# Norming and turning x tile by tile inside group A's order instead of in a stage of its own

## The chip, the cores and the metric

The kernel runs on one core of one Trainium2 chip. The metric is device microseconds for one launch, the median of several runs; the time before is 3104.64 us, the median of 3 runs (3101.61 to 3105.65).

## What is computed

Two layers of an encoder over 1024 prompt rows (8 tiles of 128 rows) and 8 x 16 sample rows (tile 8, the ninth). The change touches the head of a layer alone:

```python
def rms_norm(x, g):
    y = x * rsqrt(mean(x * x, -1) + EPS)
    return y * g
z = split_columns(rms_norm(x, w['g_in']) @ w['w_in'])   # x: (rows, 1024)
y_a = chunk_band_attention(a_q, a_k, a_v, ..., w['a_rel_bias'])
y_b = latent_attention(...)
y_c = indexed_sparse_attention(..., k_sel)              # the 256 best keys by an indexer
y_d = forgetting_attention(...)
mix = concat([y_a * silu(a_g), y_b * silu(b_g), y_c * silu(c_g), y_d * silu(d_g)], -1)
x = x + mix @ w['w_out']
x = x + sigmoid(rms_norm(x, w['g_ple']) @ w['w_ple_gate']) * (p @ w['w_ple_proj'])
```

All of it is float32.

## The kernel before

Each layer has three stages, each a block of the program; between blocks all engines meet and POOL clears the semaphores (`clear_sems`, L640 to L643).

**Stage one** (L718 to L849) brings all nine tiles of x into `xn_t`, normed, multiplied by g_in and turned so that the 1024 columns lie on partitions. Per tile t: SP loads `xt` (L732, four buffers); ACT squares it and sums the rows (`square`, L787); POOL makes 1/root (L766, L770); DVE scales the tile (L823, into one of two buffers `xn`); PE turns it, 8 transposes of 128x128 in two banks of `tb` (L846); ACT copies the first bank out, four copies with the scale g_in (L798), DVE the second, four multiplications (L814). ACT squares tile t+1 before it copies tile t. SP loads x tiles 0 to 3, then w_in's first chunk (`load_chunk`, two halves of 1024 KB), x tiles 4 to 8, the tables and the second chunk. The block ends when all that has landed but the second chunk and the bias (L753, L754) and DVE has scaled the gains (L833).

**Stage two** (L852 to L1659) does the four mixers in the order A, B, D, C. `schedule()` (L169) writes one list of steps, and every engine walks the same list in order and does its part of each step, so that a step that one engine reaches late holds all that stands behind it there. The steps that matter here, with (g, t) for group and tile: `proj` multiplies a tile of `xn_t` with a piece of w_in in the bank `pj` (`project`, L1011; ACT copies it out, `evac`, L1190); `iproj`, `tix`, `isplit`, `isc` make the indexer's scores (L1020, L1123, L1627, L1147; ACT applies relu at L1342, DVE adds up at L1489); `pick` takes the best keys (DVE, L1393 and L1396); `tqk`, `sc`, `sm`, `ex`, `tp`, `pv`, `back`, `forth`, `y` are the attention of a tile: turn q and k, scores, row maximum (DVE), exponential (ACT), turn the probabilities, times the values, and back. In A the steps of `proj` of the next tile stand between those of the attention of the present one. What PE turns, and the scores of `isc`, go through the two banks of `tb` in strict turn: `turn_bank` (L992) waits until the second last user of the banks has been copied out (`t_free`), always by ACT. The steps of `indexing()` are spread among A's by `spread_index` (L182).

**Stage three** (L1662 to L2207) does the sample rows' attention, the output projection and the gate.

```python
                    def turn_bank(key):
                        n = t_use[key]
                        if n > 2:
                            pe.wait_ge(t_free, n - 2)
                        return tb[:, (n - 1) % 2, :]
```

Of the kernel before, what the change touches and what calls it, by code (L numbers as in the profile page):

```python
# [20 lines left out]
ALU = mybir.AluOpType  # L21
ACT = mybir.ActivationFunctionType
F32 = mybir.dt.float32
# [8 lines left out]
NT = 9  # L32
# [26 lines left out]
GROUPS = [A, B, D, C]  # L59
STEPS = [(g, t) for g in GROUPS for t in range(TP)]  # L60
# [108 lines left out]
def schedule():  # L169
# [179 lines left out]
    return done  # L349
# [97 lines left out]
def count_uses(order):  # L447

    ordinal, kinds, pj, tb, ob = {}, {}, {}, {}, {}
    for key in order:  # L450
        st = key[0]
        kinds[st] = kinds.get(st, 0) + 1
        ordinal[key] = kinds[st]
        if st in ("proj", "iproj", "upq", "upk", "pj_past"):
            pj[key] = len(pj) + 1
        if st in ("tlat", "tqk", "tix", "isc", "tq", "tk", "tcum", "tp8", "t_past"):
            tb[key] = len(tb) + 1
        if st in ("turn_m", "turn_x"):
# [24 lines left out]
def build(nc, ins, outs, scratch):  # L483
    with ExitStack() as ctx:
# [155 lines left out]
        def clear_sems(used=None):  # L640
            for s in used or all_sems:
# [8 lines left out]
        w_second, band_loaded, g_loaded, x_turned = (sem("w_second"), sem("band_loaded"), sem("g_loaded"),  # L650
                                                      sem("x_turned"))
        band_masked, bias_loaded = sem("band_masked"), sem("bias_loaded")
        x_loaded = [sem(f"x_loaded{i}") for i in range(4)]
# [36 lines left out]
        of_first = x_loaded + [x_squared, x_rstd, x_normed, gains_scaled, pool_step, vec_loaded, w_first, g_loaded,  # L690
                               x_turned, t_full, t_free]
# [7 lines left out]
            s for s in all_sems if s not in (*of_first, *of_last, *weights_ahead, *w_loaded, s_load, s_id)] + [  # L699
            s for s in of_last if s in (t_full, t_free, pool_step, dve_step, pj_full, pj_free, o_free, s_full, row_max,  # L700
# [15 lines left out]
        for layer in range(DEPTH):  # L716

            with ExitStack() as mem, nc.Block() as block:  # L718
                def s1(name, shape, dt=F32):
                    return mem.enter_context(nc.sbuf_tensor(f"{name}_{layer}", shape, dt))  # L720
                XS = 4
                xt = s1("xt", [P, XS, DM])
                xn = s1("xn", [P, 2, DM])
                sqj = s1("sqj", [P, DM])
                st1 = s1("st1", [P, 2 * NT])

                @block.sync
                def _(sp):
                    def load(t):
                        if t >= XS:  # L730
                            sp.wait_ge(x_normed, t - XS + 1)
                        sp.dma_start(xt[:, t % XS, :], layer_x(layer, t)).then_inc(x_loaded[t % XS], 16)  # L732
# [8 lines left out]
                    sp.dma_start(gains[:, :, :], lay(ins["g_qk"], layer).unsqueeze(0)  # L741
                                 .to_broadcast([P, 8, HD])).then_inc(vec_loaded, 16)
                    load_chunk(sp, layer, 1, w_second)
                    sp.dma_start(band, lay(ins["bias_p"], layer)).then_inc(band_loaded, 16)
                    for dst, src in ((g_ple_c, "g_ple"), (g_cq_c, "g_cq")):
                        sp.dma_start(dst[:, :], lay(ins[src], layer)).then_inc(vec_loaded, 16)
                    sp.dma_start(g_ckv[:, :], ins["g_ckv"][bass.ds(layer, 1), :]
                                 .to_broadcast([P, CKV])).then_inc(vec_loaded, 16)
                    sp.dma_start(g_rope[:, :, :], lay(ins["g_rope"], layer).unsqueeze(0)
                                 .to_broadcast([P, 2, RR])).then_inc(vec_loaded, 16)  # L750
                    sp.dma_start(b_f[:, :], ins["b_f"][bass.ds(layer, 1), :]
                                 .to_broadcast([P, H])).then_inc(vec_loaded, 16)
                    sp.wait_ge(w_first, 2 * 16)  # L753
                    sp.wait_ge(vec_loaded, 6 * 16)  # L754

                @block.gpsimd
                def _(pool):
                    counts = {}

                    def own(s):  # L760
                        counts[s.name] = counts.get(s.name, 0) + 1
                        pool.wait_ge(s, counts[s.name])

                    for t in range(NT):
                        pool.wait_ge(x_squared, t + 1)
                        pool.tensor_scalar(st1[:, NT + t:NT + t + 1], st1[:, t:t + 1], EPS, None,  # L766
                                           ALU.add).then_inc(pool_step, 1)
                        own(pool_step)
                        pool.wait_ge(pool_step, t + 1)
                        pool.tensor_tensor(st1[:, NT + t:NT + t + 1], st1[:, NT + t:NT + t + 1],  # L770
                                           half[:, 0:1], ALU.pow).then_inc(x_rstd, 1)
                        own(x_rstd)

                @block.scalar
                def _(act):
                    counts = {}

                    def own(s):
                        counts[s.name] = counts.get(s.name, 0) + 1
                        act.wait_ge(s, counts[s.name])  # L780

                    def square(t):
                        act.wait_ge(x_loaded[t % XS], 16 * (t // XS + 1))
                        if t:
                            act.wait_ge(x_squared, t)

                        act.activation(sqj[:, :], xt[:, t % XS, :], ACT.Square, scale=DM ** -0.5,  # L787
                                       accum_out=st1[:, t:t + 1]).then_inc(x_squared, 1)
                        own(x_squared)
                    square(0)  # L790
                    for t in range(NT):
                        if t + 1 < NT:
                            square(t + 1)
                        if t == 0:
                            act.wait_ge(g_loaded, 16)
                        act.wait_ge(t_full, 2 * t + 1)
                        for k in range(4):
                            a = act.activation(xn_t[:, k, t * P:(t + 1) * P], tb[:, 0, k * P:(k + 1) * P], ACT.Copy,  # L798
                                               scale=g_in_c[:, k:k + 1])
                        a.then_inc(t_free, 1)  # L800
                        own(t_free)

                @block.vector
                def _(dve):
                    counts = {}

                    def own(s):
                        counts[s.name] = counts.get(s.name, 0) + 1
                        dve.wait_ge(s, counts[s.name])

                    def second_half(t):
                        dve.wait_ge(t_full, 2 * t + 2)
                        for k in range(4, 8):
                            x = dve.tensor_scalar(xn_t[:, k, t * P:(t + 1) * P], tb[:, 1, (k - 4) * P:(k - 3) * P],  # L814
                                                  g_in_c[:, k:k + 1], None, ALU.mult)
                        x.then_inc(x_turned, 1)
                        own(x_turned)

                    for t in range(NT):
                        dve.wait_ge(x_rstd, t + 1)  # L820
                        if t >= 2:
                            dve.wait_ge(t_full, 2 * (t - 1))
                        dve.tensor_scalar(xn[:, t % 2, :], xt[:, t % XS, :], st1[:, NT + t:NT + t + 1], None,  # L823
                                          ALU.mult).then_inc(x_normed, 1)
                        own(x_normed)
                        if t == 0:
                            dve.wait_ge(g_loaded, 16)
                        else:
                            second_half(t - 1)
                    second_half(NT - 1)  # L830
# [1477 lines left out]
```

## Time and profile before

| | |
|---|---|
| median of 3 runs | 3104.64 us |
| profiled execution | 3102.18 us, of which span 3100.4 us |
| PE busy | 2590.0 us (84%) |
| DVE busy | 1610.7 us (52%) |
| ACT busy | 1091.9 us (35%) |
| POOL busy | 462.3 us (15%) |
| mean granted clock of PE | 0.929 of full speed |
| layer 0, stage one | 6.1 to 45.0 us |
| layer 0, group A of stage two | 45.0 to about 330 us |
| layer 1, stage one | 1551.3 to 1589.4 us |

The profile is of one execution. Busy shares are means over stages with different limits, so the stages are read one by one. A row of the timeline gives the start and the length in us, the engine, the line, the operation with output<-input by the program's names, shapes, the count, and in brackets how long the engine had been idle and what ended that. PE shows each float32 matmul as two records (x16 for a projection of 8 matmuls); PEld is the load of weights, beside PE.

### The profile page before, as it was taken

What the parts mean: (1) busy time and instruction counts of PE and PEld (TensorE: products, weight loads), DVE (VectorE), ACT (ScalarE), POOL (GpSimd) and SP (SyncE); (2) the same over time, 40 slices, a digit from 0 to 9 for tenths busy, and PEclk for the clock granted to TensorE, in tenths of its full rate; (3) what the DMA queues carried; (4) which work ended last, traced back from release to release, by engine and by line L of the source; (5) the groups of instructions that cost most, each with busy time, mean ns of one, the idle gap of its engine ahead of it and who ended that gap; (6) DMA issues with size and microseconds to landing.
All of it is one profiled execution on the core that took longest, in us unless ns stands there. A gap on an engine that the chain in (4) does not pass through costs nothing. (4 is left out here: it accounts for less than half of the span.)

```text
span 3100.4 us, 34968 instructions
## 1 busy us (share of the span) xinstructions
PE 2590.0 (84%) x11330; PEld 1480.5 (48%) x11330; DVE 1610.7 (52%) x3420; ACT 1091.9 (35%) x2781; POOL 462.3 (15%) x955
## 2 busy tenths in 40 slices
PE   6788788888877888999867887888888788889998
PEld 3344455565555544444333444555655555444443
DVE  2567477765687313352125674777656873233521
ACT  3334345454543513211133343454445435132111
POOL 1210122220011112210011101222200111122100
PEclk9899999999998988999978999999999989889999
DMA  5001000100010241112040010001000102411120
GB/s 171 3 8 43 25 6 9 61 14 15 13 45 10 78 165 53 57 59 85 21 165 3 11 40 25 8 8 61 14 15 13 45 9 78 165 55 55 59 85 21
DMA packets 106637, 145.22 MB, mean 47 GB/s; under 512 B 27608, under 2 KB 85848, under 8 KB 104152
## 3 DMA queue, kind: packets, MB, share of 16 engines
q1 hardware_dynamic: 106456, 142.99, 14.0%
q8 instruction: 92, 1.51, 0.2%
q14 instruction: 89, 0.73, 0.1%
HBM read 113.81 MB, written 28.23 MB: 46 GB/s over the span
## 5 line engine op out<-in xcount | busy, mean ns | idle before, releaser
L1020 PE MATMUL pj<-w_buf,xn_t 128*128 128x512 f32 (+5 forms) x2880 | 982.5, 495 | 38.2 <-ACT sq L1211 13.5
L1020 PEld LDWEIGHTS pj<-w_buf,xn_t 128*128 128x128 f32 x2880 | 550.6, 196 | 401.7 <-issue 276.3
L1393 DVE MAX8 top<-acc 128x8 f32<-128x512 f32 (+5 forms) x384 | 343.5, 895 | 13.2
L1396 DVE MATCH_REPLACE8 acc<-top,acc 128x512 f32<-128x512 f32 (+5 forms) x384 | 336.3, 876 | 0.0
L1788 PE MATMUL sc<-xn_t,mi_t 128*128 128x512 f32 x576 | 280.3, 634 | 3.5 <-DVE xi L2114 1.8
L1008 PE MATMUL tb<-ident,probs 128*128 128x128 f32 x1104 | 174.0, 282 | 119.7 <-ACT probs L1354 36.6
L1788 PE MATMUL sc<-w_buf,xn_t 128*128 128x512 f32 x576 | 257.6, 593 | 0.0
L1354 ACT ACTIVATE probs<-probs,nmx 128x640 f32<-128x640 f32 (+7 forms) x256 | 193.3, 755 | 142.9 <-DVE nmx L1525 120.9
L1179 ACT ACTIVATE z<-pj 128x512 f32<-128x512 f32 (+2 forms) x180 | 74.2, 412 | 416.9 <-PE pj L1020 218.0
L1042 PE MATMUL sc<-kt,qt 64*128 64x512 f32 (+7 forms) x768 | 208.7, 557 | 10.3 <-ACT kt L1179 10.3
L1179 ACT ACTIVATE pt<-tb 128x512 f32<-128x512 f32 (+3 forms) x384 | 183.4, 478 | 79.5 <-PE tb L1008 69.1
L1008 PEld LDWEIGHTS tb<-ident,probs 128*128 128x128 f32 x1104 | 123.8, 141 | 181.8 <-issue 108.7
L1525 DVE CUSTOM_DVE_ANT_0 probs<-sc,ct 128x640 f32<-128x640 f32 (+7 forms) x136 | 104.7, 770 | 173.4 <-PE sc L1042 145.7
L1489 DVE SCALAR_TENSOR_TENSOR acc<-idxs,iw,acc 128x512 f32<-128x512 f32 (+3 forms) x140 | 92.2, 659 | 192.3 <-ACT idxs L1342 189.9
L1559 POOL TENSOR_SCALAR rstd<-stats 128x8 f32<-128x8 f32 (+3 forms) x90 | 24.5, 272 | 1084.1 <-DVE stats L1403 771.5
L1788 PEld LDWEIGHTS sc<-xn_t,mi_t 128*128 128x128 f32 x576 | 111.5, 202 | 133.6 <-issue 129.0
L1069 PE MATMUL ob<-pt,vv 128*64 128x128 f32 x2208 | 162.7, 295 | 10.5 <-ACT pt L1179 10.3
L1788 PEld LDWEIGHTS sc<-w_buf,xn_t 128*128 128x128 f32 x576 | 107.6, 190 | 127.4 <-issue 127.0
L1069 PEld LDWEIGHTS ob<-pt,vv 128*64 128x64 f32 x2208 | 128.7, 146 | 46.6 <-issue 36.5
L1560 POOL TENSOR_TENSOR rstd<-rstd,half 128x8 f32<-128x8 f32 (+3 forms) x90 | 138.8, 1543 | 7.5
L1008 PE MATMUL tb<-ident,qk 128*128 128x128 f32 x270 | 51.5, 319 | 93.9 <-POOL qk L1604 40.4
L1042 PEld LDWEIGHTS sc<-kt,qt 64*128 64x128 f32 (+1 forms) x768 | 89.9, 210 | 82.5 <-issue 75.9
(265 smaller groups left out, 2857.8 us busy)
## 6 DMA issues: line engine op xcount, KB each, us to landing
w_buf<-in_w_in SPq DMA_DIRECT2D x18, 1024.0 KB, 9.1
out_xs<-xi SPq DMA_DIRECT2D x18, 512.0 KB, 2.9
mix_scratch<-mixt SPq DMA_DIRECT2D x64, 128.0 KB, 1.8
xn_t<-in_w_out SPq DMA_DIRECT2D x2, 4096.0 KB, 14.3
mi<-mix_scratch SPq DMA_DIRECT2D x16, 512.0 KB, 4.3
ct<-in_a_past SPq DMA_DIRECT2D x8, 1024.0 KB, 5.6
w_buf<-in_w_gate SPq DMA_DIRECT2D x4, 2048.0 KB, 13.7
ct<-in_d_past SPq DMA_DIRECT2D x8, 1024.0 KB, 4.8
```

Source lines behind the costliest of these rows:

```text
L1008: m = nc.tensor.transpose(b[0:rows, j * P:j * P + P], src, ident[:, :])
L1020: m = nc.tensor.matmul(pj[:, 0:n], xn_t[:, k, t * P:(t + 1) * P], w[:, k, col:col + n], start=k == 0, stop=k == KC - 1)
L1042: m = nc.tensor.matmul(sc[:, (u + i - h) % 2, k0:k1], l, r, start=True, stop=not (masked and k1 == n))
L1069: m = nc.tensor.matmul(ob[64 * i:64 * i + 64, pair * P:(pair + 1) * P], v_slot(g, lo + k)[:, c0:c0 + HD], pt[:, i, k * P:(k + 1) * P], sta ...
L1179: return act.activation(dst, src, ACT.Copy, **kw)
L1354: act.activation(probs[:, u % 2, 0:n], probs[:, u % 2, 0:n], ACT.Exp, scale=-1.0, bias=nmx[:, u % 2:u % 2 + 1], accum_out=sm[:, u % 8:u % ...
L1393: link(dve.max(top8[:, :], x))
L1396: link(dve.match_replace(x, top8[:, :], x, TAKEN))
L1489: dve.scalar_tensor_tensor(out=acc[:, t % 2, k0:k1], in0=idxs[:, x % 2, 0:k1 - k0], scalar=iw[:, t % 2, i:i + 1], in1=acc[:, t % 2, k0:k1] ...
L1525: dve.tensor_tensor_reduce(dst, src, bias, -1.0, 3.4e38, ALU.add, ALU.min, m).then_inc(row_max, 1)
L1560: return pool.tensor_tensor(rstd[:, lo:hi], rstd[:, lo:hi], half[:, 0:hi - lo], ALU.pow)
L1788: m = nc.tensor.matmul(bank, lhs[:, k, :], w[:, k, j * 512:(j + 1) * 512], start=k == 0, stop=k == nk - 1)
```

## The change

Stage one is taken out. `with_x` puts its work as steps into stage two's list: `xsq` (ACT squares, POOL makes 1/root), `xn` (DVE scales, in place), `xt` (PE turns, ACT copies out both banks) and `xload` (SP loads a tile into the buffer of the tile three before). Three buffers of x lie in `kt`'s second half and in `hold_c`, which A doesn't use. The tiles come in the order 0, 1, 2, 3, 8, 4, 5, 6, 7: 0 and 1 ahead of the first projection, 2 and 3 between it and the first indexer projection, the other five in the midst of A's other tiles. SP loads x 0, the first chunk of w_in, x 1, the gains, the indexer's chunk, x 2, the second chunk and the bias before it walks the list; the tables and weights that B needs come later (`load_rest`). Every projection waits for its tile's `xt`. DVE scales the gains ahead of A's first `nmul`, POOL masks the bias at the end of A's tile 0.

```diff
+XS = 3
-    return done
+    return with_x(done)
+def with_x(keys):
+    passed, uses = 0, {}
+    for i, key in enumerate(keys):
+        if key[0] in ("proj", "iproj"):
+            uses.setdefault(key[2] if key[0] == "proj" else key[1], passed)
+        passed += pe_time(key)
+    tiles = sorted(uses, key=uses.get)
+    marks = []
+    for n, t in enumerate(tiles):
+        marks.append((max(uses[t] - 60, (n - 1) / 10), len(marks), ("xsq", t)))
+        marks.append((max(uses[t] - 40, (n - 1) / 10), len(marks), ("xn", t)))
+        marks.append((max(uses[t] - 20, (n - 1) / 10 if n else -0.1), len(marks), ("xt", t)))
+        if n + XS < NT:
+            marks.append((marks[-1][0], len(marks), ("xload", tiles[n + XS])))
...
-                    load(0)
-                    sp.dma_start(g_in_c[:, :], lay(ins["g_in"], layer)).then_inc(g_loaded, 16)
-                    for t in range(1, XS):
-                        load(t)
-                    load_chunk(sp, layer, 0, w_first)
-                    for t in range(XS, NT):
-                        load(t)
...
-                    def second_half(t):
-                        dve.wait_ge(t_full, 2 * t + 2)
-                        for k in range(4, 8):
-                            x = dve.tensor_scalar(xn_t[:, k, t * P:(t + 1) * P], tb[:, 1, (k - 4) * P:(k - 3) * P],
-                                                  g_in_c[:, k:k + 1], None, ALU.mult)
...
-            clear_sems(of_first)
...
+                def x_tile(t):
+                    return (kt[:, 2, :], kt[:, 3, :], hold_c[:, 0:DM])[(ordinal["xsq", t] - 1) % XS]
...
+                    load_x(sp, tiles[0])
+                    sp.dma_start(g_in_c[:, :], lay(ins["g_in"], layer)).then_inc(g_loaded, 16)
+                    load_chunk(sp, layer, 0, w_first)
+                    load_x(sp, tiles[1])
+                    sp.dma_start(gains[:, :, :], lay(ins["g_qk"], layer).unsqueeze(0)
+                                 .to_broadcast([P, 8, HD])).then_inc(gains_loaded, 16)
                     load_chunk(sp, layer, INDEX_CHUNK, rest_loaded)
...
+                    load_x(sp, tiles[2])
+                    load_chunk(sp, layer, 1, w_second)
+                    sp.dma_start(band, lay(ins["bias_p"], layer)).then_inc(band_loaded, 16)
                     for st, *a in order:
+                        if st == "xload":
+                            (t,) = a
+                            sp.wait_ge(t_full, t_use["xt", tiles[ordinal["xsq", t] - 1 - XS], 1])
+                            load_x(sp, t)
...
                         pj_bank(("proj", g, t, i) if g is not None else ("iproj", t))
+                        pe.wait_ge(t_free, t_use["xt", t, 1])
...
+                        if st == "xt":
+                            (t,) = a
+                            pe.wait_ge(x_normed, ordinal["xsq", t])
+                            for j in range(2):
+                                turn(turn_bank(("xt", t, j)), [x_tile(t)[:, c * P:(c + 1) * P] for c in range(4 * j, 4 * j + 4)])
...
+                        if st == "xsq":
+                            (t,) = a
+                            n = ordinal["xsq", t] - 1
+                            act.wait_ge(x_loaded[n % XS], 16 * (n // XS + 1))
...
+                            act.activation(hold_b[:, 0:DM], x_tile(t), ACT.Square, scale=DM ** -0.5,
+                                           accum_out=st1[:, t:t + 1]).then_inc(x_squared, 1)
+                        elif st == "xt":
+                            (t,) = a
+                            act.wait_ge(g_loaded, 16)
+                            for j in range(2):
+                                b = turned(("xt", t, j))
+                                for c in range(4):
+                                    x = copy(xn_t[:, 4 * j + c, t * P:(t + 1) * P], b[:, c * P:(c + 1) * P],
+                                             scale=g_in_c[:, 4 * j + c:4 * j + c + 1])
+                                x.then_inc(t_free, 1)
...
+                        if st == "xn":
+                            (t,) = a
+                            dve.wait_ge(x_rstd, ordinal["xsq", t])
+                            dve.tensor_scalar(x_tile(t), x_tile(t), st1[:, NT + t:NT + t + 1], None,
+                                              ALU.mult).then_inc(x_normed, 1)
```

How the steps move shows in the order of the instructions on an engine (row number, line, operation, output<-input, shape, count). PE from the beginning of the first layer, before (`xn` is the normed tile of x; `ik4`, `acc` and `ikt` are the indexer's):

```order
0 L837 UNCONDITIONAL_BRANCH
1 L846 MATMUL tb<-ident,xn_0 128x128 x72
2 L718 UNCONDITIONAL_BRANCH
3 L990 UNCONDITIONAL_BRANCH
4 L1020 MATMUL pj<-w_buf,xn_t 128x512 x8
5 L1020 MATMUL pj<-w_buf,xn_t 128x296 x8
6 L1008 MATMUL tb<-ident,ik4_0 128x128
7 L1020 MATMUL pj<-w_buf,xn_t 128x296 x8
```

And in the changed kernel (x tiles 0, 1 and 3 lie in `kt`, tile 2 in `hold_c`):

```order
0 L920 UNCONDITIONAL_BRANCH
1 L938 MATMUL tb<-ident,kt_0 128x128 x16
2 L953 MATMUL pj<-w_buf,xn_t 128x512 x8
3 L938 MATMUL tb<-ident,hold_c 128x128 x8
4 L938 MATMUL tb<-ident,kt_0 128x128 x8
5 L953 MATMUL pj<-w_buf,xn_t 128x296 x8
6 L938 MATMUL tb<-ident,ik4_0 128x128
7 L953 MATMUL pj<-w_buf,xn_t 128x296 x8
```

All 72 transposes stood ahead of the first projection; now 16 do, 16 follow it, and 40 stand further on.

ACT in the midst of A, after the second projection piece of tile 8 (`hold_a`, `z`, `eg` are that piece's values and gate; `iqs` the indexer's turned rows; `pt` the turned probabilities of tile 3), before:

```order
96 L1179 ACTIVATE hold_a<-pj 128x256
97 L1179 ACTIVATE z<-pj 128x256
98 L1187 ACTIVATE eg<-pj 128x256
99 L1179 ACTIVATE iqs<-tb 128x512
100 L1179 ACTIVATE idxs<-tb 64x512
101 L1179 ACTIVATE iqs<-tb 128x512
102 L1179 ACTIVATE acc<-tb 64x512
103 L1179 ACTIVATE pt<-tb 128x512 x2
```

And in the changed kernel:

```order
92 L1118 ACTIVATE hold_a<-pj 128x256
93 L1118 ACTIVATE z<-pj 128x256
94 L1126 ACTIVATE eg<-pj 128x256
95 L1118 ACTIVATE xn_t<-tb,g_in_c 128x128 x8
96 L1181 ACTIVATE hold_b,st_0<-hold_c 128x1024
97 L1118 ACTIVATE iqs<-tb 128x512
98 L1118 ACTIVATE idxs<-tb 64x512
99 L1118 ACTIVATE iqs<-tb 128x512
100 L1118 ACTIVATE acc<-tb 64x512
101 L1118 ACTIVATE pt<-tb 128x512 x2
```

The eight copies of x tile 5 and the square of tile 7 now stand between the gate and the copies that free the banks for the turned probabilities.

PE after the first projection piece of A's tile 5, before (the scores of `isc` read `ikt` and `iqs`):

```order
79 L1020 MATMUL pj<-w_buf,xn_t 128x512 x8
80 L1153 MATMUL tb<-ikt,iqs 128x512
81 L1153 MATMUL tb<-ikt,iqs 128x128
82 L1008 MATMUL tb<-ident,probs 128x128 x5
83 L1042 MATMUL sc<-kt,qt 128x512 x2
```

And in the changed kernel:

```order
82 L953 MATMUL pj<-w_buf,xn_t 128x512 x8
83 L938 MATMUL tb<-ident,kt 128x128 x8
84 L1092 MATMUL tb<-ikt,iqs 128x512
85 L1092 MATMUL tb<-ikt,iqs 128x128
86 L938 MATMUL tb<-ident,probs 128x128 x5
```

The eight transposes of x tile 6 (two uses of the banks) stand ahead of two uses by the indexer and one by the probabilities.

## Rows read from the trace of the kernel before

**Rows 1.** Busy time by stretch: length, then each engine's, granted PE clock, DMA share, GB/s
```profile
6.00:45.00 39.00, 19.71 (x73) 13.07 (x73) 17.50 (x48) 21.92 (x55) 7.21 (x19) 1.00 0.81 272
98.00:330.00 232.00, 199.47 (x797) 104.58 (x798) 155.98 (x358) 88.03 (x210) 27.51 (x33) 0.94 0.08 24
```

**Rows 2.** Timeline of PE: first turn and A's first projections, layers 0 and 1
```profile
12.74 1.97 PE L846 MATMUL tb<-ident,xn 128*128 128x128 f32 x8 [12.74 <-DVE xn L823]
...
44.97 9.63 PE L1020 MATMUL pj<-w_buf,xn_t 128*128 128x512 f32 x16 [5.55 <-PEq L643]
55.86 4.22 PE L1020 MATMUL pj<-w_buf,xn_t 128*128 128x296 f32 x16 [1.27 <-ACT sq L1211]
...
1589.38 8.84 PE L1020 MATMUL pj<-w_buf,xn_t 128*128 128x512 f32 x16 [4.78 <-PEq L643]
1599.49 4.23 PE L1020 MATMUL pj<-w_buf,xn_t 128*128 128x296 f32 x16 [1.27 <-ACT sq L1211]
```

**Rows 3.** Timeline, layer 0: ACT's square, a bank's four copies, a projection's last copy; DVE's scaling
```profile
9.70 1.06 ACT L787 ACTIVATE sqj<-xt 128x1024 f32<-128x1024 f32 x1 [2.29 <-DMA xt<-in_x]
...
14.15 1.14 ACT L798 ACTIVATE xn_t<-tb,g_in_c 128x128 f32<-128x128 f32 x4
...
55.13 0.59 ACT L1211 ACTIVATE sq<-pj 128x512 f32<-128x512 f32 x1
...
11.93 0.75 DVE L823 TENSOR_SCALAR xn<-xt,st 128x1024 f32<-128x1024 f32 x1 [11.93 <-POOL st L770]
```

**Rows 4.** First four x loads, first chunk's halves (issue, landing); layer 1's first x load
```profile
L732 SPq DMA_DIRECT2D xt<-in_x x4: 328/428/433, 6.1 to 7.9; - x4
DMA to landing us min/median/max: 3.5/6.3/7.5
...
L562 SPq DMA_DIRECT2D w_buf<-in_w_in x2: 434/1812/3191, 8.4 to 8.9; - x2
DMA to landing us min/median/max: 10.1/11.3/12.6
...
1551.31 0.34 SPq L732 DMA_DIRECT2D xt<-out_xs  x1
```

**Rows 5.** Timeline, A's tiles 2 and 4: ACT's relu and PE's turn behind a projection
```profile
167.49 1.23 ACT L1342 ACTIVATE idxs<-tb 128x512 f32<-128x512 f32 x2
...
168.23 0.52 PE L1008 MATMUL tb<-ident,probs 128*128 128x128 f32 x3 [1.48 <-ACT idxs L1342]
...
248.42 0.74 PE L1008 MATMUL tb<-ident,probs 128*128 128x128 f32 x5 [1.65 <-ACT idxs L1342]
```

**Rows 6.** Timeline, A's tile 3: PE's eight transposes, ACT's copy, PE's next turn
```profile
207.66 1.04 PE L1008 MATMUL tb<-ident,acc 128*128 128x128 f32 x8
...
208.89 0.60 ACT L1179 ACTIVATE iqs<-tb 128x512 fp32r<-128x512 f32 x1
...
210.23 0.63 PE L1008 MATMUL tb<-ident,probs 128*128 128x128 f32 x4 [0.51 <-ACT idxs L1179]
```

**Rows 7.** Timeline, end of A's tile 1: ACT's three relus, PE's turn of q and k
```profile
150.97 1.90 ACT L1342 ACTIVATE idxs<-tb 128x512 f32<-128x512 f32 x3
...
155.43 0.74 PE L1008 MATMUL tb<-ident,qk 128*128 128x128 f32 x4 [2.00 <-DVE qk L1417]
```

**Rows 8.** PE after an idle stretch, granted clock there, and a projection without one
```profile
233.19 0.66 PE L1008 MATMUL tb<-ident,qk 128*128 128x128 f32 x4 [3.60 <-DVE qk L1417]
...
237.70 8.77 PE L1020 MATMUL pj<-w_buf,xn_t 128*128 128x512 f32 x16
...
250.97 7.03 PE L1020 MATMUL pj<-w_buf,xn_t 128*128 128x512 f32 x16
...
238.00:239.00 1.00, 1.00 (x2) 0.50 0.00 0
```

**Rows 9.** By line: a wait on PE's queue, a semaphore's clearing on POOL's (min/median/max, ns)
```profile
L995 PEldq EVENT_SEMAPHORE  x414: 51/51/51, 75.4 to 2626.1; - x138
L642 POOLq EVENT_SEMAPHORE_RANGE_CLEAR  x216: 44/44/48, 5.7 to 3100.1; - x108
```

More of the change, by code:

```diff
@@ L348, in schedule @@
     assert not behind
-    return done
+    return with_x(done)
[13 more added lines that the diff above has]
+            marks.append((marks[-1][0], len(marks), ("xload", tiles[n + XS])))
+    for n, t in enumerate(tiles):
+        if n >= XS:
+            at = next(m[0] for m in marks if m[2] == ("xload", t))
+            k = next(i for i, m in enumerate(marks) if m[2] == ("xsq", t))
+            marks[k] = (max(marks[k][0], at + 0.01), *marks[k][1:])
+            marks[k + 1] = (max(marks[k + 1][0], at + 0.02), *marks[k + 1][1:])
+    marks.sort(key=lambda m: m[:2])
+    out, passed = [], 0
+    for key in keys:
+        while marks and marks[0][0] <= passed:
+            out.append(marks.pop(0)[2])
+        out.append(key)
+        passed += pe_time(key)
+    return out
 def packs_of_samples():
@@ L716, in build @@
         for layer in range(DEPTH):
[L718 to L732, printed above, removed]
-                    load(0)
-                    sp.dma_start(g_in_c[:, :], lay(ins["g_in"], layer)).then_inc(g_loaded, 16)
-                    for t in range(1, XS):
-                        load(t)
-                    load_chunk(sp, layer, 0, w_first)
-                    for t in range(XS, NT):
-                        load(t)
[L741 to L809, printed above, removed]
-                    def second_half(t):
-                        dve.wait_ge(t_full, 2 * t + 2)
-                        for k in range(4, 8):
-                            x = dve.tensor_scalar(xn_t[:, k, t * P:(t + 1) * P], tb[:, 1, (k - 4) * P:(k - 3) * P],
-                                                  g_in_c[:, k:k + 1], None, ALU.mult)
[L816 to L830, printed above, removed]
-                    dve.wait_ge(vec_loaded, 6 * 16)
-                    for i in (0, 2, 4):
-                        dve.tensor_scalar(gains[:, i, :], gains[:, i, :], HD ** -0.5, None,
-                                          ALU.mult).then_inc(gains_scaled, 1)
-                        own(gains_scaled)
-                @block.tensor
-                def _(pe):
-                    for t in range(NT):
-                        pe.wait_ge(x_normed, t + 1)
-                        for j in range(2):
-                            if t:
-                                pe.wait_ge(x_turned if j else t_free, t)
-                            for k in range(4):
-                                c = 4 * j + k
-                                m = nc.tensor.transpose(tb[:, j, k * P:(k + 1) * P],
-                                                        xn[:, t % 2, c * P:(c + 1) * P], ident[:, :])
-                            m.then_inc(t_full, 1)
@@ L1398, in _ @@
                     for st, *a in order:
-                        if st == "nsum":
+                        if st == "xn":
[3 more added lines that the diff above has]
+                                              ALU.mult).then_inc(x_normed, 1)
+                            own(x_normed)
+                        elif st == "nsum":
                             g, t = a
```

80 lines of the change are left out of this document (59 added, 21 removed).

## The prediction

> **What bounds it now.** I read the windows first. Stage one is bound by no engine: in its 39 us PE is busy 19.7, ACT 21.9 and DVE 17.5 us [rows 1], each waiting for another. Group A is PE's: 199.5 of 232 us busy, at a granted clock of 0.94, with DVE at 156.0 and ACT at 88.0 us [rows 1]. So the change takes a stage full of holes and puts its work into the stretch in which PE has the fewest. Then I read the timeline at both places. What matters is how much sooner PE comes to the work that it does either way, and what five turned tiles cost in A.
>
> Sums are against the profiled execution, 3102.2 us (span 3100.4 and 1.8 around it); the median, 3104.6, lies 2.5 above it. A measurement of this kernel tells 0.2% (6 us) from no change.
>
> **The start.** In layer 0 PE ends the indexer's first projection at 55.86 + 4.22 = 60.1 [rows 2]. What stands ahead of it in the changed kernel:
> - x 0 lands as before at 9.7 and is turned at 12.7. From the start of a square to PE's first transpose it is 12.74 - 9.70 = 3.04 us (ACT, POOL, DVE) [rows 2, 3].
> - The loads land in order. The four x tiles land from 6.1 + 3.5 = 9.7 to 7.9 + 7.5 = 15.4, the halves of the first chunk at 18.5 and 21.5 [rows 4]. A half of 1024 KB behind another takes 3.0, so a tile of 512 KB 1.5. Now x 0, the chunk and x 1 come first, two tiles fewer than x 0 to x 3 and the chunk: x 1 lands at about 21.5 - 2 x 1.5 = 18.5.
> - PE, in order, waits for x 1 before the first projection: 18.5 + 3.04 = 21.5, transposes 1.97 as in the first tile [rows 2], then the projection at its measured 9.6 [rows 2]: 33.1. The second chunk and x 2 and x 3 land meanwhile.
> - ACT copies the projection out in 55.72 - 54.60 = 1.1 [rows 2, 3] and only then squares x 2: PE turns it from 34.2 + 3.04 = 37.3. ACT's copies begin 14.15 - 12.74 = 1.4 later [rows 2, 3] and, for eight of them now, take 2 x 1.14 [rows 3]: 41.0. The square of x 3 stands behind them: PE turns it at 44.0 and starts the indexer's projection at 46.0.
> - That takes 4.2, or, begun after such holes at half pace, up to 2.6 more: the first projection lost that, 9.63 against 7.03, after an idle 5.55 [rows 2, 8]. I take the slow case, since PE does 4 us of work in the 13 before it: end at 52.8. **Gain 7.3**, 9.9 if PE is warm.
>
> Layer 1 begins at 1551.3 [rows 4] and ends the same step 52.4 later [rows 2]. The same sum with its 8.84 and its loss of 1.8 gives 45.1: **gain 7.3**, 9.1 warm. Both layers: 14.6, between 19.0 (warm) and 8.6 (x 1 no sooner than the chunk's 21.5).
>
> **The turns in A.** Of 3.5 us a tile on ACT (1.25 for the square with the read of its sum, 2.28 for the copies), 0.75 on DVE and about 1.04 on PE at full pace [rows 3, 6], it counts what stands before something that PE waits for. The banks of `tb` go round in order, so whatever PE turns next waits for ACT's copies of x.
> - Tiles 4, 6 and 7 are turned right behind a projection, ahead of two `isc` and a `tp`. Before, ACT did its relus at 167.49 and PE went on at 168.23, the wait ended by them; so again at 248.42 [rows 5]. The eight transposes lie beside ACT's copies of the projection, but the 2.28 of x stand ahead of the relus: 2.4 each with the handovers, 7.2.
> - Tile 5 stands behind a projection too, and the square of tile 7 behind it: ACT's copy of `iqs` at 208.89, which PE's turn at 210.23 waits for [rows 6], comes 2.28 + 1.25 later: 3.5.
> - Tile 8: the square of tile 5 stands ahead of the relus at 150.97, which so end at 154.1; the copies of x end at 156.4 and free the banks for `tp` and `tqk` one after the other. PE's wait of 2.00 at 155.43 [rows 7] covers a part; I take 2.0.
> - The square of tile 6 stands ahead of relus of the same kind: 1.3; tile 5's scaling on DVE lies beside it.
>
> Sum 14.0 a layer, **28.0** for both. Bounds: 8.4 (PE's own 1.04 for five tiles, less one covered by the 2.00) and 28.0.
>
> One rule speaks against this edit. The Trainium skill, TensorEngine Tiling (Array Packing), section PSUM Bottleneck, says to use both ScalarE and VectorE to empty PSUM. Stage one did so, a bank each; now ACT does both. With DVE beside ACT, as the rule has it, five turns would cost 1.1 less each and the sum would be 11 lower over both layers; the sum above goes by ACT alone.
>
> **The clock.** After an idle 3.60 PE was granted 0.50, the 1.2 GHz level, and the next projection took 8.77 against 7.03 [rows 8]. Four turns in each layer (4, 5, 6, 7) leave PE mostly idle for some 3 us. Each may cost 1.74: bounds 0 and 14. These holes are broken by short pieces, and some falls are there already; I take half, **7.0**.
>
> **Small terms.** At the end of stage two POOL clears 12 semaphores more, with all engines waiting: 12 x 2 x 0.044 = **1.1** [rows 9]. Ninety projections a layer wait for one semaphore more, 0.051 on PE's queue [rows 9]: 9.2 if all show, 0 if weight loads run ahead, which I take. The first four scalings are in the start's chain; tiles 8, 4, 6 and 7 find DVE idle nearby, else 0.75 each. The gains' scaling lies beside POOL's 1/root, the bias's mask beside PE's turns. On SP, `xload` waits only for transposes that are past when it gets there, and the later tables have the rest of A to land. The squares of tiles 8 and 4 fall where ACT waits for PE's projections.
>
> **Sum:** -14.6 + 28.0 + 7.0 + 1.1 = +21.5: 3123.7 on the profiled execution, 3126.1 on the median. I say 3125.
>
> **The rivals.**
> - *The turns are covered* (faster). ACT is busy 88 of A's 232 us [rows 1], so copies might fit beside projections of 7 us. The turns then cost the 8.4, the start is warm: 3102.2 - 19.0 + 8.4 + 1.1 = 3092.7. It decides if the turns in A cost less than the 7 to 9 us a layer that the start gives back. Against it: PE already waits for ACT at just these places [rows 5, 6]. The Trainium skill, Perfetto Trace Analysis, section Optimization Strategy, says that performance may be improved by interleaving regimes with different most-contended engines, and this is the outcome if that holds here. That the regimes differ agrees with [rows 1]; no row shows that the work fits.
> - *It evens out.* The delays of tiles 8 and 5, 5.5 a layer, are taken back where PE waits for DVE anyway (2.00 and 3.60) [rows 7, 8], and the clock holds: 3102.2 - 14.6 + 28.0 - 11.0 + 1.1 = 3105.7. Against it: at those places DVE itself waits for ACT's relus.
> - *Every turn lets the clock fall and the queue's waits show*: 3102.2 - 14.6 + 28.0 + 14.0 + 1.1 + 9.2 = 3139.9.
>
> **Chances.** Forecast 0.62, covered 0.10, evens out 0.13, the heavier case 0.15. Faster 0.10, same 0.13, slower 0.77. The range, 3102 to 3142, takes in the last two rivals and leaves out the first; the forecast's own is 3112 to 3136.
>
> **What would show it.** Right: the indexer's first projection ends 45 to 47 us after the layer's first load (54.0 and 52.4 before); in A, PE's idle time ended by ACT grows behind tiles 4 to 7, by 2 to 4 us each, and A from its second tile to B's first projection is 13 to 19 us longer. Wrong: if that stretch grows by less than 7 us, the turns are covered; if the projection ends after 50 us, the start gives less than I reckon.

## The result and the profile after

The changed kernel takes 3127.55 us (median of 12 runs, 3117.3 to 3149.42), the kernel before 3105.14 (12 runs beside them, 3101.61 to 3110.88): ratio 1.0085, 95% interval 1.0062 to 1.0107: slower by 0.85%. The profiled execution took 3124.18 us, 22.0 more than that of before; the forecast's sum was +21.5. Eight of the 12 runs lie at 3117 to 3129, at a mean granted clock of 0.924 to 0.930, and four at 3144 to 3149, at 0.916 to 0.918; no profile of one of those four was taken, and what sets them apart, beyond the lower clock, is open.

PE's timeline at the start of both layers, which answers to [rows 2]:

```profile
12.72 1.97 PE L938 MATMUL tb<-ident,kt 128*128 128x128 f32 x8 [12.72 <-DVE kt L1361]
21.95 1.97 PE L938 MATMUL tb<-ident,kt 128*128 128x128 f32 x8 [7.26 <-DVE kt L1361]
23.71 8.82 PE L953 MATMUL pj<-w_buf,xn_t 128*128 128x512 f32 x16
36.84 1.35 PE L938 MATMUL tb<-ident,hold_c 128*128 128x128 f32 x8 [4.31 <-DVE hold_c L1361]
43.07 1.97 PE L938 MATMUL tb<-ident,kt 128*128 128x128 f32 x8 [4.88 <-DVE kt L1361]
44.84 5.62 PE L953 MATMUL pj<-w_buf,xn_t 128*128 128x296 f32 x16
...
1592.45 7.82 PE L953 MATMUL pj<-w_buf,xn_t 128*128 128x512 f32 x16
...
1613.03 4.89 PE L953 MATMUL pj<-w_buf,xn_t 128*128 128x296 f32 x16
```

Each tile's chain is waited out (7.26, 4.31, 4.88 us), ended by DVE's scaling. The indexer's first projection ends at 50.46, 44.4 us after the first load at 6.10, and in layer 1 at 1617.92, 41.8 after this load:

```profile
1576.12 0.34 SPq L817 DMA_DIRECT2D kt<-out_xs  x1
```

It was 54.0 and 52.4 us: the start gains 9.6 and 10.6, together 20.2.

Group A, cut from tile 1's first projection to B's first, the same work in both kernels but for the five turned tiles. Windows by stretch, layer 0 and layer 1 (start:end, length, then busy time of PE, PEld, DVE, ACT and POOL with counts, the granted clock, the DMA share and GB/s). The kernel before:

```profile
98.94:327.60 228.66, 196.12 (x787) 102.72 (x787) 153.77 (x352) 86.50 (x207) 27.51 (x33) 0.94 0.08 24
1642.55:1870.79 228.24, 195.46 (x788) 102.08 (x787) 153.78 (x352) 86.47 (x207) 27.50 (x33) 0.94 0.08 24
```

The changed kernel:

```profile
89.44:346.14 256.70, 217.67 (x828) 115.19 (x827) 157.57 (x357) 101.34 (x253) 30.61 (x39) 0.88 0.10 30
1657.16:1901.92 244.76, 204.74 (x827) 108.92 (x827) 157.53 (x357) 101.38 (x253) 30.57 (x39) 0.93 0.10 31
```

A is 28.0 and 16.5 us longer, 44.6 together. Length less PE's busy time is PE's idle time: 32.5 and 32.8 before, 39.0 and 40.0 after, so 6.5 and 7.2 more. PE's busy time grows by 9.3 in layer 1 and by 21.5 in layer 0, for the same 40 transposes: there the granted clock is 0.88. 44.6 lost and 20.2 gained leave 24.3; the rest of the kernel gets 2.3 back. That is itself a difference: from A's end to the end of its layer, layer 0 is 6.3 us longer than before and layer 1 is 9.1 shorter.

Where the idle time comes from, by line in layer 0's stretch of A. The changed kernel:

```profile
L1092 PE MATMUL tb<-ikt,iqs 128*128 128x512 f32 (+2 forms) x31 | 15.6, 534 | 14.0 <-ACT xn_t L1118 6.8 <-ACT idxs L1301 6.0 <-ACT pt L1118 1.2
L938 PE MATMUL tb<-ident,acc 128*128 128x128 f32 x20 | 3.1, 280 | 2.8 <-ACT xn_t L1118 2.0 <-ACT pt L1118 0.7
```

8.8 us of idle time in these two lines are ended by ACT's copies of x (`xn_t`); that releaser (what ended PE's wait) is new. The same place as the first of [rows 5], tile 4's turn behind tile 3's projection, PE:

```profile
160.51 1.04 PE L938 MATMUL tb<-ident,hold_c 128*128 128x128 f32 x8
163.07 0.51 PE L1092 MATMUL tb<-ikt,iqs 128*128 128x512 f32 x1 [1.52 <-ACT xn_t L1118]
164.24 0.79 PE L1092 MATMUL tb<-ikt,iqs 128*128 128x512 f32 x1 [0.67 <-ACT xn_t L1118]
164.97 0.87 PE L938 MATMUL tb<-ident,probs 128*128 128x128 f32 x3
165.77 1.65 PE L975 MATMUL sc<-kt,qt 64*128 64x384 f32 x4
```

and ACT:

```profile
161.87 2.32 ACT L1118 ACTIVATE xn_t<-tb,g_in_c 128x128 f32<-128x128 f32 x8
164.22 0.60 ACT L1301 ACTIVATE idxs<-tb 128x512 f32<-128x512 f32 x1
```

In the kernel before:

```profile
168.23 0.52 PE L1008 MATMUL tb<-ident,probs 128*128 128x128 f32 x3 [1.48 <-ACT idxs L1342]
168.68 0.92 PE L1042 MATMUL sc<-kt,qt 64*128 64x384 f32 x4
```

The relus stand behind 2.32 us of copies, as forecast. PE waits 1.52 + 0.67 in place of 1.48 and turns for 1.04. What the forecast did not put here: PE's matmuls behind the wait take 0.87 and 1.65 in place of 0.52 and 0.92. The granted clock is 0.50, the 1.2 GHz level, from 164.9 to 168.4 us, and was 1.00 at this place in the kernel before (168.2 to 170.1). The stretch from this projection to the next is 3.9 us longer, some 1.75 by the turn and the waits, 2 by PE's slower pace.

At tile 6, the second of [rows 5], PE's waits are 1.52, 0.67 and 0.39 in place of 1.65, 0.9 more; they grow by 0.7 at tile 4, 2.3 at tile 5 and 1.3 at tile 7. With the 1.04 us that PE turns ahead of each wait, the four places come to some 1.75, 3.3, 2.0 and 2.3 us at full pace (tiles 4 to 7).

PE's busy time by line in layer 0's A, projections and scores, before and after:

```profile
L1020 PE MATMUL pj<-w_buf,xn_t 128*128 128x512 f32 (+1 forms) x304 | 131.9, 589 | 3.4 <-ACT sq L1211 2.3 <-ACT eg L1187 1.1
L1042 PE MATMUL sc<-kt,qt 64*128 64x512 f32 (+3 forms) x84 | 18.8, 557 | 1.6 <-ACT kt L1179 1.6
...
L953 PE MATMUL pj<-w_buf,xn_t 128*128 128x512 f32 (+1 forms) x305 | 137.3, 606 | 3.4 <-ACT sq L1150 2.3 <-ACT eg L1126 1.1
L975 PE MATMUL sc<-kt,qt 64*128 64x512 f32 (+3 forms) x84 | 23.0, 668 | 1.6 <-ACT kt L1118 1.6
```

Of the 21.5 us, the projections take 5.4 and the transposes of x 6.1 (5.2 at full pace); the other 10 lie in the small matmuls, 4.2 of them in the scores.

### The profile page after: what moved, and what is told of

Read it like the earlier page. It is cut to its first block and busy times, and to the rows that moved or that the text cites. A ratio compares the mean times of both kernels' runs of the same rounds, so it can differ in the third digit from the quotient of the medians.

```text
span 3122.4 us, 35082 instructions
## 1 busy us (share of the span) xinstructions
PE 2588.7 (83%) x11330; PEld 1482.9 (47%) x11330; DVE 1590.6 (51%) x3348; ACT 1112.6 (36%) x2853; POOL 463.1 (15%) x955
## 3 DMA queue, kind: packets, MB, share of 16 engines
q1 hardware_dynamic: 106456, 142.99, 13.9%
## 5 line engine op out<-in xcount | busy, mean ns | idle before, releaser
L1769 PE MATMUL sc<-w_buf,xn_t 128*128 128x512 f32 x576 | 257.6, 593 | 0.0
L1002 PE MATMUL ob<-pt,vv 128*64 128x128 f32 x2208 | 164.1, 297 | 10.8 <-ACT pt L1118 10.6
L1092 PE MATMUL tb<-ikt,iqs 128*128 128x512 f32 (+3 forms) x160 | 88.3, 572 | 53.6 <-POOL ikt L1612 16.3
## 6 DMA issues: line engine op xcount, KB each, us to landing
xn_t<-in_w_out SPq DMA_DIRECT2D x2, 4096.0 KB, 12.9
w_buf<-in_w_gate SPq DMA_DIRECT2D x4, 2048.0 KB, 13.5
```

Source lines behind the costliest of these rows:

```text
L1002: m = nc.tensor.matmul(ob[64 * i:64 * i + 64, pair * P:(pair + 1) * P], v_slot(g, lo + k)[:, c0:c0 + HD], pt[:, i, k * P:(k + 1) * P], sta ...
L1769: m = nc.tensor.matmul(bank, lhs[:, k, :], w[:, k, j * 512:(j + 1) * 512], start=k == 0, stop=k == nk - 1)
```

## The experiments

All are edits of the changed kernel, except where one says otherwise, in 4 to 12 runs each beside runs of the kernel before (medians of 3105.1 to 3106.3). A's length is that from tile 1's first projection to B's first, in layer 0 and layer 1, with the clock.

| kernel | median us | ratio to before, 95% | A, us | clock |
|---|---|---|---|---|
| before | 3105 | | 228.7, 228.2 | 0.94, 0.94 |
| changed | 3127.55 | 1.0062 to 1.0107 | 256.7, 244.8 | 0.88, 0.93 |
| turns ahead of projections | 3098.32 | 0.9960 to 0.9984 | 236.7, 236.6 | 0.93, 0.93 |
| second bank by DVE | 3145.36 | 1.0110 to 1.0136 | 257.6, 253.3 | 0.90, 0.91 |
| the same, later in DVE's list | 3119.61 | 1.0028 to 1.0054 | 249.7, 249.1 | 0.89, 0.89 |
| other start | 3122.43 | 1.0034 to 1.0071 | 256.8, 256.1 | 0.88, 0.88 |
| fewer waits | 3134.54 | 1.0079 to 1.0115 | 256.5, 244.7 | 0.88, 0.93 |
| late tiles left out | 3084.26 | 0.9919 to 0.9958 | 228.3, 228.2 | 0.94, 0.94 |
| a quarter of the copies | 3104.0 | 0.9985 to 1.0009 | 235.7, 238.1 | 0.93, 0.93 |
| late tiles turned twice | 3125.81 | 1.0047 to 1.0078 | 249.0, 249.0 | 0.91, 0.91 |
| turns ahead, other start | 3082.3 | 0.9911 to 0.9946 | 236.4, 236.1 | 0.93, 0.93 |
| both, and the hole filled | 3049.79 | 0.9808 to 0.9851 | 233.3, 235.9 | 0.95, 0.94 |
| before, the hole filled | 3079.05 | 0.9897 to 0.9928 | 227.0, 228.8 | 0.96, 0.95 |

**Turns ahead of the projections.** In `with_x`:

```diff
+        ahead = pe_time(key) if passed and key[0] == "proj" else 0
-        while marks and marks[0][0] <= passed:
+        while marks and marks[0][0] <= passed + ahead:
```

> Edit: the steps of x for the late tiles are put ahead of the projection in whose time they fall, not behind it; tile 8's turn stays. Theory 'place' (A's loss is ACT's copies of x standing ahead of the relus and the freeing of the banks that PE waits for): the copies of tiles 4, 5, 6 and 7 then run while PE is in a projection of 7 us and each tile costs PE's own 1.04 us. In the changed kernel these four steps cost 3.9 + 3.5 + 3.8 + 4.4 = 15.6 in layer 0 and about 13 in layer 1, so 11 and 9 us go: 3107 (3102 to 3112). Rival 'amount' (it is the work itself, on ACT and PE, and the clock, wherever it stands): less than 6 us go, 3121 to 3128.

Measured 3098.32, 29 us below the changed kernel, faster than the kernel before, and more than expected. Windows of A in this kernel:

```profile
89.68:326.37 236.69, 203.63 (x828) 109.94 (x828) 157.49 (x357) 101.35 (x253) 30.74 (x39) 0.93 0.10 32
1639.50:1876.05 236.55, 203.44 (x827) 109.84 (x827) 157.49 (x357) 101.40 (x253) 30.73 (x39) 0.93 0.10 32
```

ACT does the same 101.4 us, PE's idle time is back at 33.1, and the clock is 0.93 in both layers. Against the changed kernel A is 20.0 and 8.2 us shorter: 12.9 of that is idle time and 15.3 PE's busy time, nearly all of it (14.0) in layer 0. At tile 4's place ACT's copies now run inside the projection, and the wait behind it is the 1.48 of before:

```profile
151.06 1.04 PE L939 MATMUL tb<-ident,hold_c 128*128 128x128 f32 x8
151.93 7.03 PE L954 MATMUL pj<-w_buf,xn_t 128*128 128x512 f32 x16
158.40 1.03 PE L1093 MATMUL tb<-ikt,iqs 128*128 128x512 f32 x2
160.91 0.52 PE L939 MATMUL tb<-ident,probs 128*128 128x128 f32 x3 [1.48 <-ACT idxs L1302]
```

What is left of A's cost, 8.0 and 8.3 us, is PE's busy time (7.5 and 8.0, of which 5.2 are the transposes).

**Late tiles left out.** Tiles 4 to 8 have no steps, and projections read tile t mod 4:

```diff
-    tiles = sorted(uses, key=uses.get)
+    tiles = [t for t in sorted(uses, key=uses.get) if t < 4]
...
+                        t = t % 4
                         pe.wait_ge(t_free, t_use["xt", t, 1])
```

> Left out: the loads, squares, scalings and turns of tiles 4 to 8; the projections of tile t read tile t mod 4 in their place. What is left of the change is the start, the clears and the waits. By the forecast's terms 28.0 for the turns and 7.0 for the clock go: 3092.5. By the trace of the changed kernel, in which A cost 28.2 in layer 0 and 16.9 in layer 1: 3082. Rival (the loss is not in A's turns but in waits or in the later groups): under 20 us go, over 3107.

43 us go, nearer the trace's reading (3082) than the forecast's terms (3092.5). A is as long as before, so the whole of A's loss is the five tiles, and the rest of the change is worth 22 us (3084.26 against 3106.31 beside it), not the 13.5 (14.6 less 1.1) of the forecast.

**A quarter of the copies.** ACT copies one piece of four of a late tile's bank, and projections read tile t mod 4:

```diff
-                                for c in range(4):
+                                for c in range(4 if t < 4 else 1):
```

> Left out: three of four of ACT's copies of each bank of tiles 8 and 4 to 7; the projections of tile t read tile t mod 4. Squares, scalings, turns by PE, and all waits stay. Theory 'place' (ACT's copies ahead of PE's waits): 2.28 x 3/4 = 1.7 us a turn go, ten turns, 17, and some of the clock's part with them: 3104 to 3111. Rival (the turn itself on PE, its waits for scaling and banks, and the squares): under 8 go, over 3120.

23.6 us go, at the upper end of what theory 'place' allowed: three quarters of the copies carry over half of the 43, and A's clock is 0.93 in both layers with PE's turns and the waits for them all in place.

**Late tiles turned twice**, ahead of the turn that counts:

```diff
+                                if t >= 4:
+                                    for c in range(4):
+                                        nc.tensor.transpose(b[:, c * P:(c + 1) * P], ..., ident[:, :])
                                 turn(b, [...])
```

> Edit, on the changed kernel: PE turns the late tiles (8, 4 to 7) twice, the second time over the first, 8 transposes more a tile, 10 x 1.04 = 10.4 us of PE's work added. The banks are handed to ACT 0.5 and 1.0 us later, while ACT still copies the projection out. Theory 'clock' (in layer 0 A took 256.7 us with PE busy 217.7 at a granted clock of 0.88, in layer 1 244.8 with 204.7 at 0.93, for the same work and the same idle time): with fuller holes the clock holds in both layers, and the kernel gets faster by work added, 3111 to 3121. Rival 'amount': PE's added work shows, 3131 to 3138. If it lies beside ACT's copies and the clock does not care: 3124 to 3130.

The median says "beside ACT's copies" (1.7 below, within the spread). The trace says more:

```profile
88.46:337.43 248.97, 213.24 (x868) 115.77 (x868) 157.57 (x357) 101.36 (x253) 30.62 (x39) 0.91 0.10 31
1651.72:1900.74 249.02, 213.24 (x868) 115.77 (x867) 157.56 (x357) 101.38 (x253) 30.64 (x39) 0.91 0.10 31
```

With 40 transposes more (828 to 868) layer 0's A is 7.7 us shorter than in the changed kernel, and PE busy 4.4 less; layer 1's is 4.3 longer. The clock was 0.88 and 0.93 and is 0.91 in both, with 35.7 and 35.8 us of idle time. The theory's time (3111 to 3121) was not reached: that fuller holes keep the clock up is not borne out. That the two layers of the changed kernel differ by PE's pace and not by its waits is shown by their idle times alone (39.0 and 40.0).

**The second bank by DVE**, as in stage one; ACT leaves it, and the next user of the banks waits for DVE:

```diff
+                        elif st == "xt" and a[0] in LATE:
+                            dve.wait_ge(t_full, t_use["xt", t, 1])
+                            dve.wait_ge(t_free, t_use["xt", t, 0])
+                            for k in range(4, 8):
+                                x = dve.tensor_scalar(xn_t[:, k, ...], tb[...], g_in_c[:, k:k + 1], None, ALU.mult)
+                            x.then_inc(t_free, 1)
```

> Edit: in A the second bank of a turned tile (tiles 8, 4 to 7) is emptied by DVE, as stage one did it. By the rule of two engines each turn keeps 1.1 us less of ACT ahead of PE's waits: 10 x 1.1 = 11 us less, 3116. Theory 'place' expects some of that, 4 to 11 (3116 to 3123), since ACT's four copies still stand ahead of the relus and DVE comes from its picks, 0.55 us each, only when it is through with what stands ahead. Rival: DVE, which adds up the relus, is on the path itself, and nothing is gained: 3126 to 3132.

18 us slower, outside both. DVE by line, layer 0's A:

```profile
L1379 DVE TENSOR_SCALAR xn_t<-tb,g_in_c 128x128 f32<-128x128 f32 x20 | 5.6, 344 | 31.5 <-ACT xn_t L1119 31.5
```

DVE reaches the step while PE is still in the projection and stands there, 31.5 us over five tiles, with its picks and sums behind it. That explains a part of the 18 us: in its profile PE's idle time in A is 44.3 and 43.2, 5.3 and 3.1 more than in the changed kernel, and A is 0.9 and 8.5 longer. Another 8.0 us lie behind A in layer 1, where the same matmuls keep PE busy longer; why is open. So the step was put further down DVE's list:

```diff
+                        if waiting and st in ("isc", "sm", "nmul", "gate"):
+                            second_bank(waiting.pop())
```

> Edit: as in the run with two engines, DVE empties the second bank of a late tile, but it comes to it in its list only ahead of its next isc, sm, nmul or gate, behind the picks that stand there, and waits for ACT's first bank only ahead of its last copy. In the first run of this kind DVE was idle 31.5 us waiting for ACT's first banks, between 145 and 300 us. Theory (the loss there was DVE standing still in its list): that goes, and the rule gives 1.1 us a turn, 3113 to 3121. Rival (two engines in one chain of banks cost handovers of their own): 3126 or more.

3119.61, 7.9 below the changed kernel: within the range of the theory. The same line and A's windows now:

```profile
L1374 DVE TENSOR_SCALAR xn_t<-tb,g_in_c 128x128 f32<-128x128 f32 x20 | 6.0, 346 | 7.3 <-PE tb L939 5.4 <-ACT xn_t L1119 1.9
...
88.73:338.42 249.69, 212.88 (x827) 113.00 (x827) 163.57 (x377) 95.64 (x233) 30.66 (x39) 0.89 0.10 30
1649.26:1898.32 249.06, 212.25 (x827) 113.03 (x827) 163.55 (x377) 95.63 (x233) 30.67 (x39) 0.89 0.10 31
```

PE's idle time is 36.8 in both layers, 5.4 less than in the changed kernel over both and 13.9 less than with DVE standing in its list: that is the theory's effect. The clock is 0.89 in both layers, so that A is only 2.7 shorter in sum than in the changed kernel; the rest of the 7.9 is not located.

**Fewer waits.**

```diff
+                        if g in (None, A):
                             pe.wait_ge(t_free, t_use["xt", t, 1])
```

> Edit: the projections of B, C and D no longer wait for their tile's turn; A's and the indexer's still do. The forecast took 0 for these waits, since weight loads run ahead of the multiplications: 3125 to 3129. If every wait shows with 0.051 us, 63 of 90 a layer go away: 2 x 63 x 0.051 = 6.4 us less, 3121.

Nothing is gained: the median is 7.0 above the changed kernel's, outside both expectations, though the two intervals overlap, and A in its profile agrees with the changed kernel's within 0.2 us in either layer. So the forecast's 0 stands; why the median is higher is open.

**The other start**, laid out by hand in `with_x`:

```diff
+    first = {("proj", A, 0, 0): [("xsq", 0), ("xn", 0), ("xt", 0), ("xload", 3), ("xsq", 1), ("xn", 1)],
+             ("irows", 0): [("xt", 1), ("xload", 8), ("xsq", 2), ("xn", 2)],
+             ("proj", A, 0, 1): [("xt", 2), ("xload", 4), ("xsq", 3), ("xn", 3), ("xsq", 8)],
+             ("proj", A, 1, 0): [("xt", 3), ("xload", 5)]}
```

> Edit: only x 0 is turned ahead of the first projection, the indexer's first projection follows it directly, x 1 is turned behind that, x 2 ahead of A's second projection and x 3 ahead of tile 1's first. Theory (the start is bound by the order of PE's steps, each tile's chain of square, root, scaling and turn being waited out, and no load): the first projection begins at 17.5, when its chunk has landed, not at 23.7, the indexer's first ends at 31 to 33, not at 50.5, and after the turns of x 1 to x 3, 2 to 3 us each, 8 to 12 us a layer are left: 3103 to 3111. Rival: the indexer's chain through ACT and POOL behind its third projection (70 to 89 us, PE nearly idle) or the loads hold the start, and less than 4 us a layer come out: 3120 to 3128.

The start did what was expected, up to the indexer's first projection:

```profile
17.40 10.21 PE L960 MATMUL pj<-w_buf,xn_t 128*128 128x512 f32 x16 [2.77 <-DMA w_buf<-in_w_in]
28.89 4.23 PE L960 MATMUL pj<-w_buf,xn_t 128*128 128x296 f32 x16 [1.28 <-issue]
```

It ends at 33.1, not 50.5, and of that 7.2 us are left at tile 1's projection (82.26, 89.44 in the changed kernel). But the median fell by only 5, into the rival's range, and not for the rival's reason: A took 256.8 and 256.1 at a clock of 0.88 in both layers, so in its profile (3126.81, above its median) layer 1 gives 11 us back. With the turns ahead the two gains add up:

> Edit: both orders at once, the late tiles' steps ahead of the projections and the start in which only x 0 stands ahead of the first projection. Theory 'place': the two gains stand in different stretches (29 us below the changed kernel for the first, and in the trace of the second its start was 7.2 us sooner in layer 0 at tile 1's projection), so they add up: 3098 less 2 x 5 to 7, 3084 to 3090, faster than the kernel before. Rival 'clock': what the start gives goes again to falls of the granted clock later in the layer, as in the run of the start alone, whose 14 us in layer 1 were gone by 1993: 3095 to 3100.

3082.3, 45 below the changed kernel: the first theory, a little under its range.

**The hole filled.** With both orders, three moves at the head of `with_x`:

```diff
+    move([("nsum", A, 0), ("rstd", A, 0), ("nmul", A, 0)], ("proj", A, 0, 1))
+    move([("gate", A, 0), ("tqk", A, 0), ("states", A, 0)], ("iproj", 2))
+    move([("isc", 2, 0, 0), ("isc", 2, 1, 0)], ("isc", 2, 2, 0))
```

> Edit, on top of both orders: tile 0's norm steps stand ahead of A's second projection, its gate and turn ahead of the indexer's third, and the first two scores of the indexer behind tile 1's projection, which so fills PE's wait for POOL's splitting of the indexer's rows (in the changed kernel PE waits 2.4, 1.0, 5.1 and 5.7 us between 70 and 89 us). Theory: 6 to 10 us a layer below the kernel with both orders alone, 3068 to 3080. Rival: ACT and DVE, which then copy out tile 1's projection ahead of eight relus, only move the wait: within 4 us of it.

3049.79, 32 us less, far more than expected: tile 1's first projection starts at 67.7 us, not at 80.6. The same moves in the kernel before:

> Edit, on the kernel before, with its stage one: only the moves that fill PE's wait behind the indexer's third projection (tile 0's norm steps, gate and turn earlier, the indexer's first two scores behind tile 1's projection). They took 32 us off the kernel with both orders. If that wait is the same with and without a stage one (PE's next projection begins 23.6 us after the indexer's third in the kernel before, 23.7 in the changed one): 3072 to 3080, so that of the 56 us of the fastest kernel 24 belong to giving up stage one. Rival: the moves need the other start, over 3090.

3079.05, 26 us below the kernel before: the hole is there with and without a stage one. The two gains don't simply add: of the fastest kernel's 56 us, 26 to 32 belong to the hole, depending on the kernel in which it is filled, and 24 to 30 to giving up stage one in an order that starts earlier and keeps the copies off PE's waits.

**The clock over all runs.** In the six kernels in which tiles 4 to 7 are turned and copied out in full behind a projection (changed, second bank by DVE and the same later, other start, fewer waits, turned twice), A's clock is 0.88 to 0.91 in ten of twelve passes and 0.93 in two. In the five in which that work stands ahead of the projections, is cut to a quarter of the copies or is left out, it is 0.93 to 0.95 in all ten. So the lower clock goes with full turns and copies in that place; how the one brings about the other is not shown. The length of PE's idle time alone doesn't decide it: 40.0 us went with 0.93, 36.8 with 0.89.

## Why the prediction held

The time (3125 for 3127.55), the sign and the range were right, and so was the mechanism of A's waits. That the sum (+21.5) met the profile (+22.0) within 0.5 us is luck: the start gave 5.6 more than forecast, A cost 9.6 more (44.6 for 35.0), and the rest of the kernel gave 2.3 back where the sum has 1.1 lost. Of the three signs named as right, none came out whole: the indexer's first projection ends 44.4 and 41.8 us after the first load, sooner than 45 to 47; A is 16.5 longer in layer 1 but 28.0 in layer 0, where 13 to 19 was said; and PE's waits behind tiles 4 to 7 grow by 0.7, 2.3, 0.9 and 1.3 in layer 0, where 2 to 4 each was said.

- **The start**, forecast at 14.6 over both layers, gave 20.2 in the profiles, more than the upper bound of 19.0. The order of events in layer 0 was right within a microsecond (turns forecast at 21.5, 37.3 and 44.0, measured 21.95, 36.84, 43.07). Some 3.4 of the 5.6 come from an earlier begin of the indexer's projection: 44.84 for 46.0 in layer 0, and in layer 1 36.9 us after the first load for the 39.1 that the sum implies. The first projection takes 8.82 and 7.82 us, not the 9.6 and 8.84 taken over from the kernel before. The other 2.3 come from the slow case, a step that failed: it put 2.6 and 1.8 on this projection for a lower clock, and it lost 1.4 (5.62 against 4.22) and 0.7.
- **The turns in A**, 28.0: that PE waits for ACT's copies of x is shown by their rows as releaser, by the run that moves them and by the run that leaves three quarters of them out. PE's idle time in A grew by 13.7 over both layers, and the turns take 10.4 of PE's busy time, together 24.1. Place by place the size was near: for tiles 4 to 7 the forecast had 2.4, 3.5, 2.4 and 2.4, and waits and turn come to 1.75, 3.3, 2.0 and 2.3. What differs is the split: the forecast had the turns lying beside ACT's copies of the projection and all of it as waits.
- **The clock**, 7.0 with bounds of 0 and 14, is the step of A that failed. PE's busy time grew by 21.5 and 9.3, and without the turns' 5.2 a layer that leaves 16.3 and 4.1 us of slower pace, 20.4. The forecast priced it by the projection behind each hole. The projections lost 5.4 in layer 0, less than the four times 1.74 of its bound, but the small matmuls lost some 10 more, and the forecast had nothing for them. Why layer 0 lost four times as much as layer 1 is open.
- **Clears** (1.1): at the end of stage two POOL clears 56 semaphores, not 44, and its row of clears runs 3.9 and 4.2 us, not 3.1 and 3.0, about 2.0 in all. **PE's extra waits** (0): the run without most of them was no faster.
- **The rivals.** "The turns are covered", 3092.7, is close to what the other order does: 3098.32, with A 8.0 and 8.3 us longer (the rival's 8.4 for both layers is PE's eight turns of 1.04, 8.3). There the copies do fit beside a projection, once the steps stand ahead of it. The rule of the Trainium skill, Perfetto Trace Analysis, section Optimization Strategy, that interleaving regimes with different most-contended engines may help, agrees with 3098.32; 3127.55 shows that here interleaving alone was not enough. "It evens out" had the clock hold and the turns cost 17.0; A grew by 44.6. The heavier case, 3139.9, took 14.0 for the clock, nearer to the 20.4 than the forecast's 7.0, but its queue's waits did not show.
- **Two engines on PSUM.** The prediction estimated 11 us less from DVE beside ACT. Built so that DVE waits in its list it is 18 slower, built so that DVE comes later 8 faster. So the rule of the Trainium skill, TensorEngine Tiling (Array Packing), section PSUM Bottleneck, to use both engines, pays here only where the second engine's list can bear the wait.

## What to carry to other kernels

When work of an idle stage is spread over a busy one, put each piece so that the engine that empties its banks does so while the bound engine is in its longest instruction: here the same steps, one projection earlier, turned 22 us lost into 7 gained. Ask of an engine that is to help what stands behind the helping step in its list. And read the busy time of the bound engine beside its idle time: here the same turns, with nearly the same idle time, came with 9.3 us more busy time in one layer and 21.5 in the other.

## What was not expected of the hardware

The granted clock can differ between two passes over one program by more than half of what the whole change costs. In A of the changed kernel it was 0.88 in layer 0 and 0.93 in layer 1, 11.9 us apart with 39.0 and 40.0 us idle; the run with fewer waits repeats both passes within 0.2 us. In B, from one tile's second projection to the next tile's first, the kernel before, layer 0 and layer 1:

```profile
400.45:418.06 17.61, 13.42 (x64) 8.87 (x64) 14.85 (x35) 10.02 (x32) 4.15 (x11) 1.00 0.05 13
1943.36:1964.63 21.27, 17.46 (x63) 11.22 (x63) 14.86 (x35) 10.02 (x32) 4.15 (x11) 0.76 0.04 12
```

and the changed kernel:

```profile
418.82:440.11 21.29, 17.47 (x63) 11.21 (x64) 14.85 (x35) 10.02 (x32) 4.15 (x11) 0.76 0.04 11
1975.12:1992.76 17.64, 13.43 (x63) 8.87 (x63) 14.85 (x35) 10.02 (x32) 4.16 (x11) 1.00 0.04 12
```

The same instructions take 17.6 or 21.3 us, with the clock at 1.00 or 0.76, and the layer in which it falls has changed over, some 70 us behind A. The kernel without late tiles has 0.76 and 1.00 there too, the fastest kernel 0.76 in both. What decides it is open.
